# Macaron encoder on eight cores: sums of the Strassen-like operands on VectorE, and three reorderings of splits and waits

## What was changed

Four things are changed.

1. The four sums of each normalised tile are made by VectorE (`add_operands`), not by GpSimd. `xn` gets a home for all four pairs of tiles, and the sums lie in two areas that exist already (`sums` and `sq`), so that the room in memory stays the same.
2. The sum of squares goes ahead of the splits of units 4 and 5 on ScalarE and VectorE, TensorE's reduction of it moves from the middle of unit 4 to the tail of unit 3, and the broadcast of the norm from behind unit 4 into its middle. Two of the normalised tiles are made before the first hidden tiles, and the splits of units 8 to 11 stand in other places among the operands.
3. `first_down_tile` no longer waits for all three of its weight units, but for the first two, and for the third at the first hidden tile that uses it.
4. The splits of the first four output units of the mLSTM part move behind the output gate and between the steps of the heads.

Two semaphores get other names or are merged with others; nothing else is touched.

```diff
--- before.py
+++ after.py
@@ -255,8 +255,7 @@
             oc_hi = sb("oc_hi", [P, PRODUCTS, HK, TH], F32R, own)
             oc_lo = sb("oc_lo", [P, PRODUCTS, HK, TH], F32R, own)
             with ExitStack() as use:
-                xn = sb("xn", [P, 2, 2, T], F32, use)
-                s_raw = sb("s_raw", [P, 2, 4, TH], F32, use)
+                xn = sb("xn", [P, 2, HK, T], F32, use)
             t_raw = sb("t_raw", [P, 2, 4, HK * P], F32, own)
             sums = sb("sums", [P, 4, TH], F32, own)
             with ExitStack() as use:
@@ -351,6 +350,7 @@
         ctx.enter_context(nc.sbuf_tensor("spare_room", [P, 4 * T + TAPS - 1], F32))
         sq = sb("sq", [P, 2, T])
         gated = sq
+        s_raw = (sums[:, :, :], sq[:, :, :].rearrange("p a (b t) -> p (a b) t", t=TH))
         ms = sb("ms", [P, TT])
         root = sb("root", [P, TT])
         rcol = sb("rcol", [P, TT])
@@ -436,14 +436,13 @@
         hid_hi = sem("hid_hi")
         hid_lo = sem("hid_lo")
         xn_made = sem("xn_made")
-        pool_made = sem("pool_made")
-        weights_added = pool_made
+        operands_added = sem("operands_added")
+        weights_added = sem("weights_added")
         slot_hi = sem("slot_hi")
         slot_lo = sem("slot_lo")
         slot_used = sem("slot_used")
         p1_kept = sem("p1_kept")
         sums_made = sem("sums_made")
-        pair_silu = sem("pair_silu")
         h_made = sem("h_made")
         half_down = sem("half_down")
 
@@ -709,23 +708,6 @@
 
             pool.wait_ge(selected, 2)
 
-            def add_operands(k):
-
-                pool.wait_ge(xn_made, 2 * (k + 1))
-                if k >= 2:
-                    pool.wait_ge(op_lo, KT + 3 * (k - 1))
-                a11, a21 = (xn[:, k % 2, 0, HALF[h]] for h in range(2))
-                a12, a22 = (xn[:, k % 2, 1, HALF[h]] for h in range(2))
-                s2, s3, s1, s4 = (s_raw[:, k % 2, n, :] for n in range(4))
-                pool.tensor_tensor(s1, a21, a22, ALU.add).then_inc(pool_made, 1)
-                pool.tensor_tensor(s3, a11, a21, ALU.subtract).then_inc(pool_made, 1)
-                pool.wait_ge(pool_made, 4 * k + 1)
-                pool.tensor_tensor(s2, s1, a11, ALU.subtract).then_inc(pool_made, 1)
-                pool.wait_ge(pool_made, 4 * k + 3)
-                pool.tensor_tensor(s4, a12, s2, ALU.subtract).then_inc(pool_made, 1)
-
-            for k in range(HK):
-                add_operands(k)
             pool.wait_ge(unit_used, B_M)
             pool.memset(m_k[0][DQK:P, :, :], 0.0).then_inc(region_zero, 1)
             pool.wait_ge(region_zero, 1)
@@ -801,10 +783,10 @@
                                scale=consts[:, g:g + 1]).then_inc(in_hi, 1)
 
             def input_squares(s):
+                for k in range(2, KT):
+                    square(17 * s + k, x[:, k, :])
                 if s == 0:
                     split_hi(4)
-                for k in range(2, KT):
-                    square(17 * s + k, x[:, k, :])
                 split_hi(s * B_M + 5)
 
             def sqrt_stat(n, cols=slice(0, TT)):
@@ -840,13 +822,12 @@
 
             def operands_hi(k):
 
-                n = k % 2
                 act.wait_ge(xn_made, 2 * (k + 1))
-                act.activation(oc_hi[:, 0, k, :], xn[:, n, 0, HALF[0]], ACT.Copy).then_inc(op_hi, 1)
-                act.activation(oc_hi[:, 5:7, k, :], xn[:, n, 1, :].rearrange("p (a t) -> p a t", t=TH),
+                act.activation(oc_hi[:, 0, k, :], xn[:, 0, k, HALF[0]], ACT.Copy).then_inc(op_hi, 1)
+                act.activation(oc_hi[:, 5:7, k, :], xn[:, 1, k, :].rearrange("p (a t) -> p a t", t=TH),
                                ACT.Copy).then_inc(op_hi, 1)
-                act.wait_ge(pool_made, 4 * (k + 1))
-                act.activation(oc_hi[:, 1:5, k, :], s_raw[:, n, :, :], ACT.Copy).then_inc(op_hi, 1)
+                act.wait_ge(operands_added, 4 * (k + 1))
+                act.activation(oc_hi[:, 1:5, k, :], s_raw[k % 2], ACT.Copy).then_inc(op_hi, 1)
 
             def slot_split_hi(s):
 
@@ -857,7 +838,7 @@
                     u = U0 + 2 * q + (1 if j == 6 else 0)
                     act.wait_ge(raw_landed[u % RING], 16 * (u // RING))
                 else:
-                    act.wait_ge(weights_added, 4 * HK + 3 * q + (0, 2, 1, 1, 0, 3)[j])
+                    act.wait_ge(weights_added, 3 * q + (0, 2, 1, 1, 0, 3)[j])
                 if s < SLOT_RING:
                     act.wait_ge(unit_used, U0 - RING + s // 2 + 1)
                 else:
@@ -882,7 +863,7 @@
             def pair_gate(q, n):
 
                 act.wait_ge(sums_made, PRODUCTS * q + 6 + n)
-                act.activation(gated[:, n, :], gated[:, n, :], ACT.Silu).then_inc(pair_silu, 1)
+                act.activation(gated[:, n, :], gated[:, n, :], ACT.Silu).then_inc(silu_ready, 1)
 
             def after_product(q, j):
 
@@ -931,21 +912,21 @@
                         square(k, x[:, k, :])
                 split_hi(RING - 1)
                 input_squares(0)
+                sqrt_stat(0)
                 split_hi(6)
-                sqrt_stat(0)
+                keep_rs(0)
                 split_hi(7)
-                keep_rs(0)
+                operands_hi(0)
+                operands_hi(1)
                 hidden(0)
                 hidden(1)
-                operands_hi(0)
                 hidden(2)
                 split_hi(8)
-                operands_hi(1)
+                operands_hi(2)
                 split_hi(9)
-                operands_hi(2)
-                operands_hi(3)
                 hidden(3)
                 split_hi(10)
+                operands_hi(3)
                 split_hi(11)
                 hidden(4)
                 for s in range(LEAD):
@@ -1060,7 +1041,7 @@
                 sqrt_stat(3)
                 split_hi(ub + M_GATE + 3)
                 keep_rs(1)
-                for u in range(M_Q, M_OUT):
+                for u in range(M_Q, M_OUT - 3):
                     if u == M_O + 4:
                         out_gate(0)
                     split_hi(ub + u + 3)
@@ -1093,11 +1074,14 @@
                 out_gate(1)
 
                 act.activation(gate_b15[:, 1:2], ones[:, 0:1], ACT.Sqrt)
-                split_hi(ub + M_OUT + 3)
+                split_hi(ub + M_OUT)
                 head_squares(0)
                 head_sqrt(0)
+                split_hi(ub + M_OUT + 1)
                 head_squares(1)
                 og_round(0)
+                split_hi(ub + M_OUT + 2)
+                split_hi(ub + M_OUT + 3)
                 head_sqrt(1)
                 head_squares(2)
                 head_sqrt(2)
@@ -1382,8 +1366,6 @@
 
             def input_squares(s):
                 for k in range(KT):
-                    if k == 2 and s == 0:
-                        split_lo(4)
                     q = 17 * s + k
                     dve.wait_ge(sq_ready, q + 1)
                     if k == 0:
@@ -1391,6 +1373,8 @@
                     else:
                         dve.wait_ge(acc_done, q)
                         dve.tensor_tensor(acc[:, :], acc[:, :], sq[:, q % 2, :], ALU.add).then_inc(acc_done, 1)
+                if s == 0:
+                    split_lo(4)
                 split_lo(s * B_M + 5)
 
             def stat_ms(n):
@@ -1421,24 +1405,38 @@
 
             def normalise(k):
 
+                for n in range(2):
+                    g, tile = gain_col(0, 0, n * HK + k), n * HK + k
+                    dve.scalar_tensor_tensor(out=xn[:, n, k, :], in0=x[:, tile, :], scalar=consts[:, g:g + 1],
+                                             in1=rs[:, :], op0=ALU.mult, op1=ALU.mult).then_inc(xn_made, 1)
+
+            def add_operands(k):
+
+                dve.wait_ge(xn_made, 2 * (k + 1))
                 if k >= 2:
                     dve.wait_ge(op_lo, KT + 3 * (k - 1))
-                for n, tile in enumerate((k, k + HK)):
-                    g = gain_col(0, 0, tile)
-                    dve.scalar_tensor_tensor(out=xn[:, k % 2, n, :], in0=x[:, tile, :], scalar=consts[:, g:g + 1],
-                                             in1=rs[:, :], op0=ALU.mult, op1=ALU.mult).then_inc(xn_made, 1)
+                else:
+                    dve.wait_ge(acc_done, KT)
+                a11, a21 = (xn[:, 0, k, HALF[h]] for h in range(2))
+                a12, a22 = (xn[:, 1, k, HALF[h]] for h in range(2))
+                s2, s3, s1, s4 = (s_raw[k % 2][:, n, :] for n in range(4))
+                dve.tensor_tensor(s1, a21, a22, ALU.add).then_inc(operands_added, 1)
+                dve.tensor_tensor(s3, a11, a21, ALU.subtract).then_inc(operands_added, 1)
+                dve.wait_ge(operands_added, 4 * k + 1)
+                dve.tensor_tensor(s2, s1, a11, ALU.subtract).then_inc(operands_added, 1)
+                dve.wait_ge(operands_added, 4 * k + 3)
+                dve.tensor_tensor(s4, a12, s2, ALU.subtract).then_inc(operands_added, 1)
 
             def operands_lo(k):
 
-                n = k % 2
```

(45 more changed lines are left out.)

## The program it belongs to

```python
# D_MODEL 1024, D_FF 2816, SEQ 512, DEPTH 2; layer 0: mLSTM, layer 1: window attention
for i in range(DEPTH):
    g = norm_g[i]
    f1 = swiglu(rmsnorm(x, g[0]), ffn_w_gate[i, 0], ffn_w_up[i, 0], ffn_w_down[i, 0])
    x = x + 0.5 * rmsnorm(f1, g[1])
    hm = rmsnorm(x, g[2])
    y = mlstm_mixer(hm, ...) if i == 0 else swa_mixer(hm, ...)
    x = x + rmsnorm(y, g[3])
    f2 = swiglu(rmsnorm(x, g[4]), ffn_w_gate[i, 1], ffn_w_up[i, 1], ffn_w_down[i, 1])
    x = x + 0.5 * rmsnorm(f2, g[5])

def rmsnorm(x, g):
    return x * rsqrt(mean(x * x, -1) + 1e-6) * g

def swiglu(h, w_gate, w_up, w_down):
    return (silu(h @ w_gate) * (h @ w_up)) @ w_down
```

## The kernel as it stood

| | before |
|---|---|
| median of the timed runs | 846.94 us |
| profiled execution, its own time | 846.4 us |
| span of its slowest core (core 1) | 844.6 us |
| spans of the eight cores | 841.2 to 844.6 us |
| TensorE busy | 797.3 us (94%) |
| VectorE busy | 661.2 us (78%) |
| ScalarE busy | 516.8 us (61%) |
| GpSimd busy | 23.3 us (3%) |
| share of the chain of waits by engine | PE 76%, DVE 11%, ACT 5%, issue 3%, DMA 2%, POOL 1% |

### Profiler output for the unedited kernel

The page is one execution under the profiler, slowest core; times in us unless marked ns, Lnnn a source line. Parts: engine busy times, 40 slices in busy tenths (PEclk is TensorE's granted clock), DMA queues, the critical chain, the costliest instruction groups (busy, mean ns, idle before and its releaser), DMA issues.

```text
span 844.6 us, 11526 instructions; the slowest of 8 cores (841.2 to 844.6 us)
## 1 busy us (share of the span) xinstructions
PE 797.3 (94%) x4225; PEld 672.1 (80%) x4225; DVE 661.2 (78%) x953; ACT 516.8 (61%) x755; POOL 23.3 (3%) x39
## 2 busy tenths in 40 slices
PE   6995999999989999999999898999999998879995
PEld 5884999999988888898888696888788887656663
DVE  4687899999996232259498678999889998678997
ACT  5544555445573222246646658888888888778675
POOL 0051000000000000010000001000000000000000
PEclk9997999999999999999999989999999999979998
DMA  7611233332342433323637959999999999999992
GB/s 206 199 51 50 92 109 100 101 100 101 101 142 79 123 93 98 114 70 108 199 125 232 324 161 321 325 337 321 340 320 342 323 337 327 333 334 331 335 327 69
DMA packets 50808, 171.07 MB, mean 203 GB/s; under 512 B 5432, under 2 KB 8760, under 8 KB 50752
## 3 DMA queue, kind: packets, MB, share of 16 engines
q1 hardware_dynamic: 50752, 170.33, 63.0%
HBM read 170.05 MB, written 0.26 MB: 202 GB/s over the span
## 4 chain that ended last, share of the span: by engine, by line
PE 76%; DVE 11%; ACT 5%; issue 3%; DMA 2%; POOL 1%; DVEq 0%; SPq 0%; ACTq 0%; POOLq 0%
PE ps L1991 67%; PE ps L1997 4%; DVE w_lo L1309 2%; PE ps L2358 2%; DMA raw<-stream 2%; ACT w_hi L782 1%; PE ps L2181 1%; PE ps L2376 1%; DVE tail_lo L1309 1%; DVE xn L1428 1%; DVE xt L1800 1%; PE ps L2170 1%; DVE tb L1615 1%; DMA raw<-gate_up 1%; DVE m_q L1615 1%
## 5 line engine op out<-in xcount | busy, mean ns | idle before, releaser
L1309 DVE TENSOR_TENSOR w_lo<-raw,w_hi 128x1024 fp32r<-128x1024 f32 (+1 forms) x82 | 97.5, 1200 | 70.3 <-ACT w_hi L782 69.5
L782 ACT ACTIVATE w_hi<-raw 128x1024 fp32r<-128x1024 f32 (+1 forms) x82 | 83.9, 1034 | 75.3 <-PE ps L1991 61.8
L1991 PE MATMUL ps<-oc_hi,w_hi 128*128 128x256 f32 x448 | 126.8, 283 | 0.0
L1991 PE MATMUL ps<-oc_hi,w_lo 128*128 128x256 f32 x448 | 126.8, 283 | 0.0
L1991 PE MATMUL ps<-oc_lo,w_hi 128*128 128x256 f32 x448 | 126.8, 283 | 0.0
L1991 PEld LDWEIGHTS ps<-oc_hi,w_hi 128*128 128x128 f32 x448 | 86.0, 192 | 0.2 <-issue 0.2
L1991 PEld LDWEIGHTS ps<-oc_hi,w_lo 128*128 128x128 f32 x448 | 86.0, 192 | 0.0
L1991 PEld LDWEIGHTS ps<-oc_lo,w_hi 128*128 128x128 f32 x448 | 86.0, 192 | 0.0
L1991 PE MATMUL ps<-w_hi,xs_hi 128*128 128x512 f32 (+1 forms) x180 | 73.8, 410 | 3.1 <-DVE w_lo L1309 1.6
L1991 PE MATMUL ps<-h_hi,w_hi 128*128 128x512 f32 (+1 forms) x198 | 73.3, 370 | 2.4 <-DVE w_lo L1309 2.4
L1991 PE MATMUL ps<-h_hi,w_lo 128*128 128x512 f32 (+1 forms) x198 | 73.1, 369 | 0.0
(11 more groups left out here) (315 smaller groups left out, 1875.9 us busy)
## 6 DMA issues: line engine op xcount, KB each, us to landing
raw<-stream SPq DMA_DIRECT2D x69, 512.0 KB, 11.0
deep_mix<-stream SPq DMA_DIRECT2D x54, 512.0 KB, 18.5
raw<-gate_up SPq DMA_DIRECT2D x41, 512.0 KB, 4.5
deep_x<-stream SPq DMA_DIRECT2D x36, 512.0 KB, 17.3
deep_x_hi<-stream SPq DMA_DIRECT2D x36, 512.0 KB, 17.8
deep_x_lo<-stream SPq DMA_DIRECT2D x36, 512.0 KB, 17.9
spare<-stream SPq DMA_DIRECT2D x18, 512.0 KB, 17.2
raw<-down SPq DMA_DIRECT2D x16, 512.0 KB, 3.8
```

Of the source, the lines that this page charges most:

```text
L782: act.activation(hi[:, at, cols], src[:, cols], ACT.Copy).then_inc(hi_split, 1)
L1309: dve.tensor_tensor(lo[:, at, cols], src[:, cols], hi[:, at, cols].bitcast(F32), ALU.subtract).then_inc(lo_split, 1)
L1991: ins = pe.matmul(dst, lhs, rhs, start=start and n == 0, stop=stop and n == 2)
```

## Timing with the edit

The kernel now needs 0.51% less time.

The changed kernel takes 842.51 us (median of five runs, 841.81 to 842.70) against 846.94 us before: a ratio of 0.9949, 95% interval 0.9936 to 0.9961. That is 4.4 us faster, where 12.5 us were forecast, and outside the range of 830.0 to 841.5 us. In what follows, executions in which a pair of cores ran at a visibly lower clock (about 0.95 in place of 0.98) are left out of the times, and such cores out of the means over cores; of the five of the kernel before this leaves 845.95, 846.01 and 846.94 us, so that the gain is 3.4 to 4.4 us, and 4.3 us by the ratio.

The account below looks back on a forecast made before the run. TensorE was taken to set the end, busy for 94% of the span. First SwiGLU 7.5, first down tile 3 and heads 2 sum to 12.5 us, so 846.9 - 12.5 = 834.4 us, range 830.0 to 841.5.

Parts of the forecast that it names:

- Term of the first SwiGLU: First SwiGLU: the 8.47 us gap before unit 10 and about 2 us of clock go, about 3 us return; net 7.5 us.
- new waits: First SwiGLU: about 3 us of new short TensorE waits, at unit 7, the first product and the third.
- Term of the first down tile: First down tile: it starts without the 2.42 us wait for the third weight unit; 2.5 to 3.5 us, say 3.
- The step that failed: the heads: mLSTM heads: scores come earlier, but the same splits then stand before the output; part of 3.05 us returns, 2 us.
- the gain to be kept to the end: Stages after the changed ones: TensorE holds them, so the whole gain, 12.5 us, is kept to the end.
- The rival that the prediction named: Moved output-unit splits delay later heads and units, VectorE's fuller list moves the first gap to the products; 848 us, no own chance.

## Afterwards

### Why the prediction was wrong

**What made the kernel faster.** The main cause of the measured 4.4 us is that VectorE makes the sums of the normalised tiles itself, in an order of splits made for that. Before, TensorE stood still for 8.47 us ahead of unit 10 of the first SwiGLU and then ran at a clock of 0.50; in the changed kernel that gap is gone and the first down tile starts 9.4 us earlier on the median core, 8.8 us earlier on the latest. With the sums alone put back on GpSimd, in the new order, the kernel took 849.6 to 852.4 us and the down tile started 11 us later than in the changed kernel. The sums on VectorE in the old order were not run. The prediction had this mechanism.

**Term of the first SwiGLU, forecast net 7.5 us: right in size.** It was 8.47 us of idle and about 2 us of clock, less 3 us of new waits. The new waits are 3.79 us (0.43, 0.30, 1.18 and 1.88), and two of the eight cores lose another 1.5 us to a clock of 0.89 behind the last of them: 166.36 us from the first product to the down tile against 164.9 to 165.1. Three of the four waits were named in the prediction (unit 7, first product, third product); the largest, 1.88 us for sums of products behind the sums of the next weights, was not. Without the 2.42 us that belong to the next term, the down tile comes 7.0 us earlier on the median core.

**A side of it that was not priced.** Before, VectorE's own work was slowed while GpSimd read and wrote: a subtraction of 128x256 took 0.96 us at 52.17 us of the span, beside one of GpSimd's sums that took 1.60 us (others took 0.74), and 0.42 us at 44.84 us. In the changed kernel all four of these subtractions take 0.42 us. Rows of the kernel before (core 1), then of the changed one (core 7):

```profile
51.24 1.60 POOL L725 TENSOR_TENSOR s_raw<-xn,s_raw 128x256 f32<-128x256 f32 x1
52.17 0.96 DVE L1435 TENSOR_TENSOR oc_lo<-xn,oc_hi 128x256 fp32r<-128x256 f32 x1
```

```profile
58.55 0.42 DVE L1433 TENSOR_TENSOR oc_lo<-xn,oc_hi 128x256 fp32r<-128x256 f32 x1
```

The Trainium skill, "SBUF — State Buffer", section "SBUF: two separate sides", says that GpSimd and a VectorE operation with two SBUF inputs share one pair of ports as an exclusive lock; by that rule one of two such operations waits for the other. The trace agrees with it, 0.96 against 0.42 us: the slow subtraction ends only behind that sum of GpSimd's (53.13 against 52.84 us).

**Term of the first down tile, forecast 3 us: right.** The wait of 2.42 us is gone. Three cores also lost 1.6 us to a low clock behind it (0.86 from 252 to 264 us, 1.00 on the others; 151.4 us from the down tile to the turn of x, against 149.8), and all need 149.8 us now.

**Up to here the sum was 10.5 us, and 8.8 to 10.3 us arrived** at the turn of x in the mLSTM part (404.20 to 395.43 us on the latest core, 403.04 to 392.76 on the median one).

**The step that failed: the heads, forecast as a gain of 2 us.** Moving the splits of the output units between the heads' steps costs. With these splits alone put into the kernel before, it took 849.2 us against 846.6; with them alone taken out of the changed kernel, it took 837.5 us, where the changed kernel took 842.5 us and, on a third chip, 840.5. The prediction saw the 3.05 us in which TensorE waits for scores that stand behind a split, and took most of it as gain. In the kernel before, that split was itself late because its weights had not landed (core 1):

```profile
482.88 1.06 ACT L782 ACTIVATE w_hi<-raw 128x1024 fp32r<-128x1024 f32 x1 [1.20 <-DMA raw<-stream]
483.97 1.23 DVE L1309 TENSOR_TENSOR w_lo<-raw,w_hi 128x1024 fp32r<-128x1024 f32 x1 [1.03 <-ACT w_hi L782]
485.11 1.28 DVE L1676 SCALAR_TENSOR_TENSOR m_sc<-ps,m_e 128x512 f32<-128x512 f32 x2
```

The change takes this wait for a landing away. But the split of output unit 2, 1.0 us on ScalarE and 1.2 us on VectorE, one after the other, was moved from there to the place between the turn of the first heads and the low part of their output (`xs_lo`), on which output unit 0 waits (changed kernel, core 7; the two splits of the first row are those of output units 2 and 3):

```profile
488.15 2.01 ACT L764 ACTIVATE w_hi<-raw 128x1024 fp32r<-128x1024 f32 x2
489.24 1.22 DVE L1293 TENSOR_TENSOR w_lo<-raw,w_hi 128x1024 fp32r<-128x1024 f32 x1 [1.50 <-ACT w_hi L764]
491.50 0.86 DVE L1719 SCALAR_TENSOR_TENSOR xs_lo<-ps,half_gain,xs_hi 128x128 fp32r<-128x128 f32 x3
```

From that turn to output unit 0 it takes 5.1 us in place of 2.4, TensorE stands still for 2.82 us, and the clock is then 0.62, so that the output units take 15.3 us to the boundary, where the token SwiGLU begins, in place of 13.9. Before, the stretch from the first values to output unit 0 took 14.3 to 20.0 us, mean 17.3, as the landing of a weight unit had it; after, 17.05 us on every core. The wait that was named was real, but what replaced it is as long, and 1.5 us of slower output units come on top: from the first values to the boundary a core needs 32.6 us on average, 31.2 before.

**What the prediction left out: the loads, and the slowest core.** It took the gain to be kept to the end because TensorE holds the later stages. Behind the boundary they do on average: from there to the end the cores need 331.9 us before and 332.1 after (means). But the stage of the output-gate units and heads is held by loads: the changed kernel's slowest core waits 4.93 us there for a landing, and from 465 to 475 us the queues are at a full share and move 363 GB/s. In the profiled execution three of the eight cores, those that reach this stage last (down tile at 245.1 us or later), need 12.9 to 13.7 us from scores to values, the others 8.6 to 10.8. These three are also the three that end last, at 838.4 to 840.3 us against 830.9 to 836.6. So the median core gained 8.2 us and the slowest, which is the metric, 4.3. (Over all timed executions the difference is smaller: the slowest core ends 4.5 us after the median one on average, 2.5 us in the kernel before.) With eight loads of later units issued behind those of output units 0 to 3, the stretch took 8.6 to 8.75 us on every core and the kernel 838.0 to 838.7 us.

**Where the forecast gain went,** in the profiled executions, on the latest core at each mark: 1.7 us are missing at the turn of x (8.8 in place of 10.5), 3.1 us more are lost from there to the boundary where 2 were to be gained, and 1.4 us behind the boundary (5.7 to 4.3), a stretch in which cores of one execution differ by 1.6 us (331.5 to 333.1).

**How the two go together.** With the splits in their old places and the eight loads issued later the kernel took 836.0 to 836.7 us, 1 to 2 us less than with either alone. The costs overlap; the eight loads then delay output units 4 to 7, in front of which they stand (ScalarE waits 3.10 us at one of them). What stays open is why the late cores wait longer for the same loads. No run shows it. Nor is it shown why taking back the splits, which are issued behind these waits, brought the slowest core 4 to 5.5 us and the median core only some 3 us; with three executions of that kernel, part of it may be chance.

**The rival that the prediction named,** that the moved splits of the output units delay the later heads and units, was half of what happened. Its other half, that VectorE's fuller list merely moves the first gap to the products, was not.

### What to carry to other kernels

When a piece of work is taken from in front of one wait, look at once for the wait that it now stands in front of, and price that with the same care, its clock behind it included: a gap of 3 us named in a trace is no gain of 3 us if 2.2 us of serial work go to the only chain that has no slack. Where the metric is the slowest of several cores, read the same stage on all of them: a gain made early is kept only by the cores that are not held by a landing later. And a queue should not hold units that are needed 50 us later in front of those needed next, as long as it has room afterwards (here its share was 0.29 for the next 11 us). A wait that stands behind a piece of work is to be followed one step further: here the split that the scores stood behind was itself waiting for its weights to land.

### What was not expected of the hardware

The clock fell to its lower level behind idle time of TensorE of only 1.88 us on two of eight cores (0.89 over the 10 us behind it) and not on the other six, with the same gap of 1.88 to 1.90 us on each. In the four other profiled executions with this gap (the changed kernel again, the splits put back, the loads later, and both) the same 1.5 us were lost on 16 of 28 cores. The cost was about as much as the gap. So the same short gap has a price that differs from core to core, and in the changed kernel's profiled execution two of the three cores that end last are the two that paid it.
